# A transformer block on eight cores: the two column tiles of TensorE take different output columns instead of even and odd contraction blocks

## What was changed

Each column tile now takes its own 512 output columns: tile 0 the first half, tile 1 the second, over all contraction blocks. One bank of 128 partitions then holds 64 rows by 1024 columns, complete, with nothing to add.

- `own_columns` replaces `own_half`: two products for each block, both with the same activations.
- `h` is kept as [128, 512] in this layout (`x_own` and the output too). VectorE adds the LRU half, then the attention half, straight from PSUM. `turn_h` transposes it in four plain transposes; one VectorE operation makes `u2`. `turn_x`, `turn_z`, `add_row_halves` and `carry_h` are gone.
- The MLP goes in panels of 1024: up 0, up 1, down 0, up 2, down 1, up 3, down 2, down 3. ScalarE takes ReLU at the evacuation and squares after four plain transposes.
- The sums of squares of the two halves of a row are added by a product with `sel` (`sum_halves`), then the mean on VectorE and the power on GpSimd. After the last panel y = bank + h.
- The residual and the final gains are loaded from ScalarE's queue after `pv_done`; their loads and waits leave SyncE's queue. The final gains are spread by the load, so `spread_row` goes.

```diff
-FF_PANELS = D_FF // COLS
-LAG = 2
...
+FF_PANELS = D_FF // D_MODEL
+PANELS = [("up", 0)]
+for _j in range(1, FF_PANELS):
+    PANELS += [("up", _j), ("down", _j - 1)]
+PANELS.append(("down", FF_PANELS - 1))
+UNITS = UNIT_MLP + 4 * len(PANELS)
...
-                if n == UNIT_MLP + 5:
-
-                    sp.wait_ge(prob_turned, PAIRS)
-                    sp.dma_start(xo[:, :], x_own).then_inc(xo_in, 16)
-                if n == UNIT_MLP + 8:
-
-                    sp.wait_ge(pv_done, 1)
-                    sp.dma_start(gain_row[:, :], final_g).then_inc(final_gain_in, 16)
...
-            pool.wait_ge(h_sq_done, 2)
-            add_sums(N2_HALVES)
-            inverse_rms(N2, rstd2_ready, N2_HALVES)
...
+            pool.wait_ge(h_mean, 1)
+            inverse_root(N2, rstd2_ready)
...
-            def own_half(b, e, act, n, cols, first, last):
-
-                return pe.matmul(bank(b)[e * OWN:(e + 1) * OWN, :], act, raw[raw_slot(n)][:, cols], start=first, stop=last)
+            def own_columns(b, act, n, k, first, last):
+
+                for e in range(2):
+                    done = pe.matmul(bank(b)[e * OWN:(e + 1) * OWN, :], act, raw[raw_slot(n)][:, (2 * k + e) * COLS:(2 * k + e + 1) * COLS],
+                                     start=first, stop=last)
+                return done
...
+            def turn_h():
+
+                pe.wait_ge(h_ready, 1)
+                for i in range(4):
+                    last = pe.transpose(bank(H_TURN)[:, i * P:(i + 1) * P], h[:, i * P:(i + 1) * P], ident)
+                last.then_inc(h_turned, 1)
...
+            def sum_halves(b, col, ready, done):
+
+                pe.wait_ge(ready, 1)
+                pe.matmul(bank(b, 1), sel, sum_sq[:, col:col + 1], start=True, stop=True).then_inc(done, 1)
...
-            turn_x()
-            pe.wait_ge(lru_mean, 1)
+            turn_h()
             keep_warm(5, 8)
-            turn_z(0)
-            turn_z(1)
-            add_row_halves()
-            pe.wait_ge(u2_ready, 2)
+            pe.wait_ge(u2_ready, 1)
...
             act.wait_ge(pv_done, 1)
+            act.dma_start(h[:, :], x_own).then_inc(xo_in, 16)
+            for hf in range(2):
+                act.dma_start(final_gain[hf * OWN:(hf + 1) * OWN, :], final_g[:, hf * COLS:(hf + 1) * COLS].to_broadcast([OWN, COLS]))\
+                   .then_inc(final_gain_in, 16)
...
+            dve.wait_ge(out_done, 1)
             dve.wait_ge(lru_rstd, 1)
...
+            dve.wait_ge(xo_in, 16)
+            dve.scalar_tensor_tensor(h[:, :], bank(LRU_BANK), rstd[:, LRU:LRU + 1], h[:, :], ALU.mult, ALU.add).then_inc(lru_added, 1)
+            dve.wait_ge(out_done, 2)
+            dve.wait_ge(att_rstd, 1)
+            dve.wait_ge(lru_added, 1)
+            dve.scalar_tensor_tensor(h[:, :], bank(ATT_BANK), rstd[:, ATT:ATT + 1], h[:, :], ALU.mult, ALU.add).then_inc(h_ready, 1)
```

More of the change, by code:

```diff
@@ L378, in wait_raw @@
                 pe.wait_ge(raw_in[raw_slot(n)], 16 * (raw_uses(n) + 1))
[L380 to L385, removed]
             def turn_rows(n):
@@ L530, in output @@
                         wait_raw(n)
-                    for hf in range(2):
-                        last = own_half(into[hf], i % 2, mix[:, kb, :], n, slice((2 * k + hf) * COLS, (2 * k + hf + 1) * COLS),
-                                        i < 2, i >= CB - 2)
+                    last = own_columns(into, mix[:, kb, :], n, k, i == 0, i == CB - 1)
                     if i == 1:
@@ L550, in turn_z @@
                 last.then_inc(h_turned, 1)
-            def add_row_halves():
-                for hf in range(2):
-                    pe.matmul(bank(H_BANKS[hf]), sel, z_rows[:, hf, :], start=True, stop=True).then_inc(h_summed, 1)
+            def sum_halves(b, col, ready, done):
+                pe.wait_ge(ready, 1)
+                pe.matmul(bank(b, 1), sel, sum_sq[:, col:col + 1], start=True, stop=True).then_inc(done, 1)
             def up(j, i):
                 if j >= 2:
-                    pe.wait_ge(z_evac, j - 1)
+                    pe.wait_ge(relu_done, j - 1)
@@ L571, in turn_up @@
             def turn_up(j):
-                pe.wait_ge(z_evac, j + 1)
+                pe.wait_ge(relu_done, j + 1)
                 if j >= 2:
[L575 to L582, removed]
@@ L584, in down @@
-            def down(j, i):
[L585 to L590, removed]
+                    pe.wait_ge(f_ready, j - 1)
+                for i in range(4):
+                    last = pe.transpose(bank(SEL_BANKS[j % 2])[:, i * P:(i + 1) * P], relu[:, j % 2, i * P:(i + 1) * P], ident)
+                last.then_inc(sel_done, 1)
@@ L591, in down @@
+            def down(j, i):
+                for q in range(KB):
+                    kb = KB * j + q
+                    n, k = UNIT_MLP + 4 * i + q // 2, q % 2
                     if k == 0:
@@ L594, in down @@
                         pe.wait_ge(last_half_in, 16)
[L595 to L598, removed]
+                    if q == 0:
+                        pe.wait_ge(f_ready, j + 1)
+                    last = own_columns(DOWN_BANK, f[:, kb, :], n, k, kb == 0, kb == D_FF // P - 1)
+                    if q in (1, 5):
                         last.then_inc(unit_used, 1)
-                last.then_inc(down_done, 1)
+                    elif q in (3, 7):
+                        last.then_inc(down_done, 1)
+                    if q == 3 and j == FF_PANELS - 2:
+                        turn_up(FF_PANELS - 1)
             def keep_warm(b, count):
@@ L662, in _ @@
                 else:
[L663 to L667 removed]
                     down(j, i)
+            sum_halves(Y_SUM, FIN, y_sq2_done, y_summed)
         @block.scalar
@@ L833, in _ @@
             branch_square(0, att_sq_done)
[L835 to L844 removed]
+            act.wait_ge(h_ready, 1)
@@ L864, in _ @@
             for j in range(FF_PANELS):
                 evacuate_up(j)
[L866 to L876 removed]
+                square_up(j)
@@ new lines, in row_mean @@
+            def row_mean(b, col, ready, done):
+                dve.wait_ge(ready, 1)
+                dve.tensor_scalar(mean_sq[:, col:col + 1], bank(b, 1), 1.0 / D_MODEL, EPS, ALU.mult, ALU.add).then_inc(done, 1)
+            row_mean(H_SUM, N2, h_summed, h_mean)
+            dve.wait_ge(down_done, 2 * FF_PANELS)
+            dve.tensor_tensor(y[:, :], bank(DOWN_BANK), h[:, :], ALU.add).then_inc(y_ready, 1)
+            dve.wait_ge(final_gain_in, 32)
+            dve.wait_ge(y_ready, 1)
+            dve.tensor_tensor(y_gained_rows[:, :], y[:, :], final_gain[:, :], ALU.mult).then_inc(y_gained, 1)
@@ L1146, in weight_units @@
     for kind, j in PANELS:
-        units += columns(w_up, j * COLS) if kind == "up" else contraction(w_down, j * COLS)
+        if kind == "up":
+            for q in range(2):
+                units += contraction(w_up[:, D_MODEL * j:D_MODEL * (j + 1)], COLS * q)
+        else:
+            for q in range(2):
+                units += contraction(w_down, D_MODEL * j + COLS * q)
     return np.ascontiguousarray(np.stack(units))
@@ L1190 @@
     for core in range(CORES):
-        out[0, owned(core)] = results[core]["out_rows_dram"]
+        halves = results[core]["out_rows_dram"]
+        out[0, owned(core)] = np.concatenate([halves[:OWN], halves[OWN:]], axis=1)
     return out
```

164 lines of the change are left out of this document (53 added, 111 removed).

## What the kernel has to compute

```python
u = rms_norm(h, norm1_g);  z = u @ w_in            # q, k, v, xl, gl, each 512 columns
attn = dilated_attention(q, k, v);  lru = rg_lru_branch(xl, gl, ...)
mixed = concatenate([rms_norm(attn, attn_out_g), rms_norm(lru, lru_out_g)])
h = h + mixed @ w_out                               # 1024 x 1024
u = rms_norm(h, norm2_g)
f = square(relu(u @ w_mlp_up))                      # 1024 x 4096
h = h + f @ w_mlp_down                              # 4096 x 1024
return rms_norm(h, final_g)
```

## Where the time went without the edit

| | |
|---|---|
| time, median of 3 runs | 202.34 us (201.90 to 202.48) |
| profiled execution | 202.04 us |
| its span, slowest core (7) | 200.2 us |
| spans of the 8 cores | 194.2 to 200.2 us |
| PE, PE weight loads, DVE, ACT, POOL busy | 91%, 58%, 39%, 39%, 16% |
| moved by DMA | 52.99 MB, mean 265 GB/s |

### Profiler output for the unedited kernel

One profiled execution on the slowest core, in us unless ns is written; L12 is line 12 of the kernel. 1 busy time (PEld: TensorE's weight loads), 2 busy tenths in 40 slices (PEclk: granted clock), 3 DMA queues, 4 the chain that ended last, 5 costly groups with the idle time before them and its releaser, 6 DMA issues.

```text
span 200.2 us, 2237 instructions; the slowest of 8 cores (194.2 to 200.2 us)
## 1 busy us (share of the span) xinstructions
PE 183.0 (91%) x878; PEld 117.0 (58%) x878; DVE 77.8 (39%) x115; ACT 78.7 (39%) x126; POOL 32.9 (16%) x52
## 2 busy tenths in 40 slices
PE   8369999988999999999979999999999999999930
PEld 8369888866868686788854593433444444534300
DVE  0028979586988995735930032000000000000060
ACT  2239795757416457299260203330202112021041
POOL 1101557999700000000010101000000000000001
PEclk9959999999999999999996999999999999998896
DMA  4999999999606239996079999999999999994002
GB/s 134 228 313 327 343 346 313 322 350 344 264 3 209 83 139 344 308 318 278 0 255 300 315 331 321 363 340 331 360 350 352 340 345 345 349 372 196 0 0 54
DMA packets 8412, 52.99 MB, mean 265 GB/s; under 512 B 1105, under 2 KB 1233, under 8 KB 2642
## 3 DMA queue, kind: packets, MB, share of 16 engines
q1 hardware_dynamic: 7794, 51.65, 76.4%
q0 software_dynamic: 320, 1.05, 1.7%
q10 hardware_dynamic: 288, 0.16, 0.3%
HBM read 52.59 MB, written 0.26 MB: 264 GB/s over the span
## 4 chain that ended last, share of the span: by engine, by line
PE 63%; DMA 15%; DVE 9%; ACT 7%; SPq 2%; issue 2%; POOLq 0%; POOL 0%; DVEq 0%; ACTq 0%
PE ps L372 34%; DMA raw<-w_stream_dram 15%; PE ps L480 5%; PE ps L360 4%; PE ps L362 4%; PE ps L361 4%; DVE hidden L973 2%; DVE w_lo L898 2%; ACT w_hi L687 2%; PE ps L467 2%; PE ps L466 2%; SPq L229 1%; DVE gate_i L972 1%; PE ps L490 1%; PE ps L518 1%
## 5 line engine op out<-in xcount | busy, mean ns | idle before, releaser
L372 PE MATMUL ps<-raw,f 128*64 128x512 f32 x128 | 30.8, 625 | 0.0
L372 PE MATMUL ps<-raw,u 128*64 128x512 f32 x128 | 30.3, 598 | 0.0
L1094 DVE COPY z_rows<-ps 64x512 f32<-64x512 f32 x1 | 0.7, 694 | 69.8 <-PE ps L372 69.8
L898 DVE TENSOR_TENSOR w_lo<-raw,w_hi 128x2048 fp32r<-128x2048 f32 (+1 forms) x12 | 23.1, 1933 | 6.2 <-ACT w_hi L687 6.2
L372 PEld LDWEIGHTS ps<-raw,f 128*64 128x64 f32 x128 | 11.4, 142 | 18.4 <-issue 18.4
L687 ACT ACTIVATE w_hi<-raw 128x2048 fp32r<-128x2048 f32 (+1 forms) x12 | 19.4, 1626 | 4.0 <-DMA raw<-w_stream_dram 2.1
L360 PE MATMUL ps<-w_hi,u 128*128 128x512 f32 x48 | 19.9, 414 | 0.0
L362 PE MATMUL ps<-w_hi,u 128*128 128x512 f32 x48 | 18.8, 391 | 0.0
L361 PE MATMUL ps<-w_lo,u 128*128 128x512 f32 x48 | 18.7, 389 | 0.0
L859 ACT ACTIVATE relu<-ps 128x256 f32<-128x256 f32 x8 | 3.1, 384 | 37.6 <-PE ps L480 37.6
L372 PEld LDWEIGHTS ps<-raw,u 128*64 128x64 f32 x128 | 9.5, 136 | 13.9 <-issue 13.5
(11 more groups left out here) (138 smaller groups left out, 256.6 us busy)
## 6 DMA issues: line engine op xcount, KB each, us to landing
raw<-w_stream_dram SPq DMA_DIRECT2D x45, 1024.0 KB, 16.3
xs<-x_rows_dram SPq DMA_DIRECT2D x4, 512.0 KB, 14.6
raw<-w_stream_dram SPq DMA_DIRECT2D x2, 512.0 KB, 29.1
gain<-norm_g_dram SPq DMA_DIRECT2D x1, 512.0 KB, 9.2
gate_w<-gate_w_dram POOLq DMA_DIRECT2D x1, 512.0 KB, 6.8
xo<-x_own_dram SPq DMA_DIRECT2D x1, 512.0 KB, 5.6
mask<-pad_mask_dram POOLq DMA_DIRECT2D x1, 256.0 KB, 5.7
out_rows_dram<-y_out SPq DMA_DIRECT2D x2, 128.0 KB, 2.3
```

The costliest lines, as they stand in the source:

```text
L372: return pe.matmul(bank(b)[e * OWN:(e + 1) * OWN, :], act, raw[raw_slot(n)][:, cols], start=first, stop=last)
L898: dve.tensor_tensor(w_lo[s][:, part], raw[raw_slot(n)][:, part], w_hi[s][:, part].bitcast(f32), ALU.subtract)\
```

## Timing with the edit

The kernel now needs 6.9% less time.

| | before | after |
|---|---|---|
| time against before, ratio | 1 | 0.9315 (95%: 0.926 to 0.937) |
| profiled execution | 202.04 us | 187.77 us |
| its span | 200.2 us (core 7) | 185.8 us (core 1) |
| last product of the MLP to the end | 8.3 us | 6.0 us |
| TensorE idle for want of weights in the MLP | 0 | 4.4 us (1.2 to 4.5 on the eight cores) |

The ratio times the 202.12 us of before (median of four runs) is 188.3 us; 186.7 was forecast. Two of the four executions of after, 194.8 and 195.0 us, had two cores at a granted clock of 0.90 where the others show 0.97 to 0.98, and stand outside the ratio.

What follows compares the result with a forecast made beforehand. TensorE was taken to bound the kernel before, with the weight stream just behind. TensorE's end at 178.0 plus a tail of 6.55 made 184.55 us of span; 1.84 and 0.3 on top gave 186.7 us, range 184.0 to 191.0.

Steps and rivals of the forecast that it cites:

- What bounds it: Before, TensorE sets everything after 104 us; the weight stream ends only 8.7 us ahead of it and limits larger gains.
- Products at an unchanged price: Output projection and MLP: products on alternating column tiles cost nothing extra, 256 MLP records at 0.221, 56.6 us as before.
- The rival of lost overlap: Column tiles stop overlapping, 256 records cost 61 us more and the run takes 247 us; chance 0.02.
- Ahead of the MLP: Between output projection and first `up` product: about 3.4 us instead of 7.4, the first `up` 4.0 us earlier.
- The stream: Weight loads from SyncE's queue: the empty stretch from 93.4 to 101.3 us fills, the last weight lands 6.1 us earlier.
- What meets what: End of the MLP: TensorE waits for the last weight until 177.1 and ends at 178.0, 13.9 us sooner.
- The residual from ScalarE's queue: Residual load, needed by 113.3, lands at 109 to 112.8, hidden; its late landing as a rival: 191.7 us, chance 0.05.
- The tail: After the MLP's last product, from adding the bank and h to the store: 6.55 us against 8.3, 1.7 less.
- Signs: Windows from 93 to 101 us nearly full; weight waits only at the end; wrong if `h` waits for its load.
- The full failure of the fill: The queue's idle stretch is not filled, the last weight lands at 182 to 183.2, 192.8 us; chance 0.05.
- The low clock: TensorE's standstills at 114 and the stream's end bring low clock stretches, 1.7 us each: 187.1 to 188.8 us; chance 0.15.
- TensorE as the last to end: The stream gains more than forecast, so TensorE's own end at 176.7 sets the run, 185.4 us; chance 0.15.

Runs made afterwards that it cites:

- run 1: The changed kernel with the two waits put back into SyncE's queue, no load moved: ratio to before 0.965, 194.9 us.
- run 2: The kernel before with only its loads of xo and gain_row moved to ScalarE's queue and both waits gone from SyncE's queue: ratio 1.0003.
- run 3: The changed kernel with 16 warming products ahead of the MLP instead of 8: ratio to before 0.934.
- run 4: The changed kernel without the eight warming products ahead of the MLP: ratio to before 0.936.
- run 5: The changed kernel with 1.05 MB more loaded during the MLP, into y_out from ScalarE: ratio to before 0.958, profiled run 190.67 us.
- run 9: The changed kernel with its last four units in halves, warming products ahead of the halves and the final gains as one row: ratio to before 0.940.
- run 11: The changed kernel with its last unit of weights loaded whole instead of in two halves: ratio to before 0.942.
- run 12: The changed kernel with its last unit loaded whole and the final gains as one row spread by TensorE: ratio to before 0.9285.
- run 7: The changed kernel with its last four units of weights loaded as two halves each, with a semaphore for each second half: ratio to before 0.9395.
- run 8: The changed kernel with its last four units in halves and two warming products ahead of each half but the last: ratio to before 0.944.
- run 10: The changed kernel as it is, timed again: ratio to before 0.933.

## Afterwards

### Why the prediction held, and the step that missed

*What bounds it.* Right, and the point of this case: TensorE before, the weight stream after. Runs 1 and 2 show the switch, runs 3 and 4 that TensorE's work ahead of the MLP has become free, run 5 that bytes have not, and the table above that the last product keeps to the last landing.

*Products at an unchanged price.* Right. Sixteen records on tiles 0, 1, 0, 1 took 3.65 us, and the profile has 596 ns for each in `up` and `down`. From 116.10 to 179.83 are 63.7 us; less the 4.4 of waits it is 59.3, the figure of the forecast. The rival of lost overlap is out.

*Ahead of the MLP.* 3.4 us forecast, 3.3 measured on core 1.

*The stream.* The fill is right. It moved the last landing of core 7, for which the sum was made, by 6.6 us (184.46 to 177.85), 6.1 forecast, and the mean of the eight cores by 5.2. The short gap near 100 us isn't there on core 1; on core 0 the stream falls to 193 GB/s between 98 and 100. The rule on the shared HBM domain (the Trainium skill, HBM Reference, Specifications) fits: 348 GB/s in the filled windows of core 1 with its neighbour streaming, where core 7 alone had shown 410, and no pair of cores above 654 together.

*What meets what.* This is the step that missed, in its sizes. Forecast: the last weight at 183.2 - 6.1 = 177.1, TensorE done 0.88 behind it, at 178.0. Measured on core 7: the last landing at 177.85, the last product done at 179.08. Three terms make up the 1.1 us. The starting point was read too early. In the earlier trace rows the window from 183 to 184 still holds 66 GB/s, and its second half (core 7 of before), with two engines of sixteen at work, shows that this isn't all from before 183.2:

```profile
183.50:184.00 0.50, 0.50 (x4) 0.16 (x2) 0.00 (x0) 0.00 (x0) 0.00 (x0) 0.50 0.12 49
```

The last signal came at 184.46, so the term 183.2 was 1.26 us too small. The fill gave 0.5 more than forecast. And the term behind the last weight, the four records alone, measured 1.23 instead of 0.88: where TensorE waits for the last half (cores 2, 3 and 5), handover and stationary loads bring it to 1.12. Core 1, which set the time, had its last landing 0.75 us later than core 7, at 178.59, and ended at 179.83, 1.8 us past the forecast; what delayed it against core 7 isn't shown. That the units land at even distances held about: the last half unit landed 2.4 to 2.9 us behind unit 30 on the eight cores, where 3.0 us are a unit at 350 GB/s.

*The residual from ScalarE's queue.* Forecast as landing at 109 to 112.8, hidden. On core 1 it was issued at 100.48 and VectorE could add it at 111.37, 10.9 us later, against 5.6 for twice the bytes before. VectorE waited for this load on all eight cores, 1.3 to 4.2 us, which the forecast had named as a sign of being wrong. On cores 0, 1, 2 and 7 the output projection hid the wait. It didn't on cores 3 to 6, whose output projection ran at the full clock: TensorE waited 1.4 to 2.5 us for `h` there, 0.9 on the others. In order of time on core 6:

```profile
111.45 0.75 DVE L1025 SCALAR_TENSOR_TENSOR h<-ps,rstd,h 128x512 f32<-128x512 f32 x1 [4.20 <-DMA h<-x_own_dram]
...
113.15 0.66 PE L519 MATMUL ps<-consts,h 128*128 128x128 f32 x4 [2.51 <-DVE h L1029]
113.64 3.00 PE L574 MATMUL ps<-ones 128*128 128x128 f32 x16
```

TensorE stood still for 2.51 us instead of 0.85. Behind this gap the granted clock averaged 0.57, so mostly 1.2 GHz, in the window from 114 to 118 (on the other cores it stayed at 1.00 there), and the warming products took 3.00 us instead of 1.95. Together that is 2.7 us. Core 6 still ended at 183.2, ahead of core 1: its waits for weights came to 1.2 us only. The residual came sooner than the 15.9 us median of the weights and later than it would alone. This agrees with the Trainium skill, DMA: Bandwidth & Descriptors, Queues, rings and completion order, by which the engines take packets of each queue in turn: a share, not a place at the end.

*The tail.* 6.55 us forecast, 6.0 measured, since the pieces follow each other with less between them. This half microsecond stands against the 1.8 us of the missed step: 185.8 us of span instead of 184.55. That the error of the sum is no larger is in this part luck.

*Signs.* Waits for weights were to come on the last unit or two, and to begin not before about 165 us. They came on two to four units, and began at 163.9 us on core 3 and 164.5 on core 4, whose MLP had started earliest (112.2 and 114.6, against 115.3 to 116.6 on the others). In all TensorE waited 1.2 to 4.5 us, where the sum had 1.3.

*Rivals.* The full failure of the fill (192.8 us) is what run 1 shows, 194.9. The low clock came, on core 6, and did not set the time. TensorE as the last to end was seen only in run 9. The two column tiles went on overlapping.

*Open.* Why one DMA engine can end 3 us behind the others, as on core 0, and which one it is; and why the gain row is worth more than its bytes.

### What to carry to other kernels

Before pricing a cut on the engine that sets the end, look in the windows for what ends just behind it; here the weights landed 7.5 us before TensorE was done (3.0 on core 1), and a 15 us cut would have been half lost. A wait in a queue that issues loads in order holds up every later load, so a small transfer with a late condition belongs in another queue; the gain shows only once the stream is the bound, so try both edits together as well as alone. Take the end of the stream from the last landing, not from the window in which the traffic thins out: 1.3 us lay between the two readings. Behind it count the handover and the stationary loads as well as the products, here 1.12 us for records of 0.88.

### What the runs showed of the hardware

- At the end of a 75 us stream one of 16 DMA engines was up to 3 us behind the others on core 0 of after (share 0.06 to 0.09 from 175 to 178 us; 15 signals of unit 30 by 173.04, the last at 175.99). On the other cores the last signal of each of the last loads came 0.01 to 0.73 us behind the fifteenth.
- The last product ended 1.12 to 1.25 us behind the landing of the last half unit in after and 1.98 behind that of a whole one (runs 11 and 12, but for core 3 of run 11).
- With all eight cores streaming, each moved 336 to 341 GB/s from 103 to 170 us (after).
- 1.05 MB more in the saturated stretch moved the mean landing of the last weights and the profiled run by 2.9 us each, and the ratio by rather 5 (run 5).
- Halving the row length of a load from 8 to 4 KB went with 193 to 195 GB/s at a DMA share of 0.93 to 0.99, against 345 at 1.01 for whole units (runs 7 and 8).
- Three short waits on TensorE, 1.3 to 1.8 us each, left the clock of core 1 at 1.00 up to the last product (after). In run 7 waits of 1.0 to 2.8 us were followed by 1.2 GHz on cores 1, 2, 5, 6 and 7, and waits of up to 1.9 us not on 0, 3 and 4. In runs 10 and 11 one wait each, of 1.94 and 1.96 us, was followed by it (core 6, core 3).
